# Seven block products for three of four slab pairs of the w_glu and p_ssm projections, with joins in one bank and gate products on GpSimd

**Profile.** The page is one execution under the profiler, slowest core; times in us unless marked ns, Lnnn a source line. Parts: engine busy times, 40 slices in busy tenths (PEclk is TensorE's granted clock), DMA queues, the critical chain, the costliest instruction groups (busy, mean ns, idle before and its releaser), DMA issues.

```text
span 1137.1 us, 20194 instructions
## 1 busy us (share of the span) xinstructions
PE 1122.3 (99%) x8160; PEld 1039.2 (91%) x8160; DVE 728.0 (64%) x1195; ACT 574.5 (51%) x1084; POOL 253.2 (22%) x211
## 2 busy tenths in 40 slices
PE   9999999999999999999999999999999999999997
PEld 8999999999779999998889988899889889989986
DVE  6465899997784645554774463574859438626845
ACT  6564666654797533344655342554237416614642
POOL 1066888871110000000000000000044025013203
PEclk9999999999999999999999999999999999999999
DMA  9453336455103543353556204214422323242152
GB/s 218 136 145 86 98 97 174 137 152 169 44 2 99 174 132 94 116 180 107 177 157 208 70 19 130 74 40 167 117 68 76 112 74 95 74 129 68 56 174 84
DMA packets 154141, 128.76 MB, mean 113 GB/s; under 512 B 15712, under 2 KB 127264, under 8 KB 153728
## 3 DMA queue, kind: packets, MB, share of 16 engines
q1 hardware_dynamic: 142560, 114.76, 34.4%
q10 hardware_dynamic: 11488, 12.70, 3.3%
HBM read 110.73 MB, written 16.84 MB: 112 GB/s over the span
## 4 chain that ended last, share of the span: by engine, by line
PE 82%; ACT 7%; DVE 4%; POOL 2%; issue 2%; ACTq 2%; DMA 1%; POOLq 0%; DVEq 0%
PE gp L2416 24%; PE gp L2822 13%; PE sp L2822 13%; PE gp L3140 6%; PE sp L3140 6%; PE gp L2899 4%; PE gp L2726 3%; PE gp L3093 2%; PE sp L3058 1%; ACT sc L1237 1%; PE sp L2726 1%; ACTq L1114 1%; PE sp L2929 1%; ACT raw L1050 1%; POOL raw L809 1%
## 5 line engine op out<-in xcount | busy, mean ns | idle before, releaser
L1663 DVE TENSOR_TENSOR wL<-wraw,wH 128x1024 fp32r<-128x1024 f32 x139 | 180.9, 1303 | 156.8 <-ACT wH L963 154.4
L963 ACT ACTIVATE wH<-wraw 128x1024 fp32r<-128x1024 f32 x139 | 146.4, 1054 | 202.6 <-PE sp L2822 46.0
L2416 PE MATMUL gp<-aH,wH 128*128 128x288 f32 (+2 forms) x800 | 173.5, 298 | 0.0
L2416 PE MATMUL gp<-aH,wL 128*128 128x288 f32 (+2 forms) x800 | 171.4, 296 | 0.0
L2416 PE MATMUL gp<-aL,wH 128*128 128x288 f32 (+2 forms) x800 | 171.2, 296 | 0.0
L911 POOL TENSOR_TENSOR comb<-wraw 128x512 f32<-128x512 f32 x12 | 16.3, 1355 | 645.2 <-DMA wraw<-in_w_ff 578.3
L2416 PEld LDWEIGHTS gp<-aH,wH 128*128 128x128 f32 x800 | 129.3, 189 | 1.9 <-issue 1.8
L2416 PEld LDWEIGHTS gp<-aL,wH 128*128 128x128 f32 x800 | 129.8, 189 | 0.0
L2416 PEld LDWEIGHTS gp<-aH,wL 128*128 128x128 f32 x800 | 129.8, 189 | 0.0
L2822 PE MATMUL gp<-wH,fH 128*128 128x512 f32 x208 | 81.2, 390 | 0.0
L2822 PE MATMUL gp<-wL,fH 128*128 128x512 f32 x208 | 80.9, 389 | 0.0
(11 more groups left out here) (549 smaller groups left out, 2839.7 us busy)
## 6 DMA issues: line engine op xcount, KB each, us to landing
wraw<-in_w_ff SPq DMA_DIRECT2D x64, 512.0 KB, 4.3
wraw<-in_w_in SPq DMA_DIRECT2D x36, 512.0 KB, 4.2
gates_scratch<-sq ACTq DMA_DIRECT2D x16, 288.0 KB, 2.2
gate<-gates_scratch SPq DMA_DIRECT2D x16, 288.0 KB, 4.2
wraw<-in_p_att SPq DMA_DIRECT2D x8, 512.0 KB, 4.2
wraw<-in_w_glu SPq DMA_DIRECT2D x8, 512.0 KB, 4.0
wraw<-in_p_ssm SPq DMA_DIRECT2D x8, 512.0 KB, 3.8
wraw<-in_w_out SPq DMA_DIRECT2D x8, 512.0 KB, 3.9
```

Source lines behind the costliest of these rows:

```text
L963: s_.activation(halves_of(t, j)[0][:], wraw[w][:], ACT.Copy).then_inc(wh_done, 1)
L1663: v.tensor_tensor(low[:], wraw[w][:], high[:], ALU.subtract).then_inc(wl_done, 1)
L2416: last = mm(gp[:, b + h, 0:n], w[:, k, :], y[:, k, c0:c0 + n], start=(k == 0 and w is wH[s] and y is xh), stop=(k == KT - 1 and w is wL[s]))
```

**Timings so far.**

| what | us |
|---|---|
| time, median of 3 runs (lowest to highest) | 1140.31 (1140.18 to 1142.34) |
| profiled execution, span | 1137.1 |
| TensorE busy (matmuls) | 1122.3 (99%) |
| VectorE busy | 728.0 (64%) |
| ScalarE busy | 574.5 (51%) |
| GpSimd busy | 253.2 (22%) |

**Task.**

```python
y_ssm = gelu(y_ssm + ssm_d * u)
y_ssm = y_ssm * sigmoid(y_ssm @ w_glu)                  # w_glu (1024, 1024)
mixed = sigmoid(g_s) * (y_ssm @ p_ssm) \
      + sigmoid(g_a) * (att @ p_att)                    # p_ssm, p_att (1024, 1024)
x = x + rmsnorm(mixed @ w_out)
...                                                     # cross-attention
h = rmsnorm(x)
x = x + rmsnorm(square(relu(h @ w_ff1)) @ w_ff2)        # w_ff1 (1024, 4096), w_ff2 (4096, 1024)
```

**Modification.** In w_glu and p_ssm, slabs 0 and 1 stay as they are; slabs 2 to 7 go as three pairs each, with seven products of 12 matmuls for a pair. The left operands are blocks of y (channels by tokens in 2x2 blocks) and sums of them (S1 to S4: GpSimd forms S1 and S3, VectorE S2 and S4), the right operands are blocks of the weight pair, three of them combinations from GpSimd (`zcomb`). T1's combination is written in place into the raw slab. Products accumulate onto one another in the same PSUM bank; ScalarE keeps copies of the bank after RA0, T2 and T1 (`keep`), and VectorE joins 11, 22 and 12 from them, while 21 is read straight from the bank by ScalarE. The same join replaces `sum_p16`, `sum_p165` and the joins of before in the feed-forward part. The product of y with the sigmoid and the product of p_ssm's pairs with their gate move from VectorE to GpSimd. Some loads are put at other places, two raw weight slots are added, and the transfers of the gates and of the memory rows are reordered. The core:

```diff
+        PRODUCTS = ("RA0", "RA1", "T2", "T1", "T3", "RB1", "T4")
+        OPERANDS = ("RA", "T2", "T1", "T3", "RB1", "T4")
+        TWINS = [t0 + 2 * p for t0 in (T_GLU, T_PSSM) for p in (1, 2, 3)] + \
+                [T_FF + 16 * q + 2 * p for q in range(1, QUARTERS) for p in range(4)]
...
-        PAIR_BANK = ((sp_[:, 2, 0:HT], sp_[:, 3, 0:HT], sp_[:, 1, 0:HT], gp[:, 0, 0:HT]),
-                     (sp_[:, 0, 0:HT], gp[:, 1, 0:HT], gp[:, 2, 0:HT], gp[:, 3, 0:HT]))
+        SPB = (sp_[:, 1, 0:HT], sp_[:, 2, 0:HT], sp_[:, 3, 0:HT])
+        GPB = (gp[:, 1, 0:HT], gp[:, 0, 0:HT], gp[:, 2, 0:HT])
+        def pair_bank(n):
+            return (SPB if number(n) % 2 else GPB) if n < 6 else (GPB if number(n) % 2 else SPB)
...
+            def z_sum_1(i):
+                g.tensor_tensor(timed(zsum["S1"]), z_block(0, 1), z_block(1, 1), ALU.add).then_inc(z13_ready, 1)
+            def z_sum_3(i):
+                g.tensor_tensor(timed((bS3, uS3)[i]), z_block(0, 0), z_block(0, 1), ALU.subtract).then_inc(z13_ready, 1)
+            def gate_ssm(j):
+                p, e = j // 2, j % 2
+                if p == 0:
+                    pool.wait_ge(evac_act, ACT_BEFORE[T_GLU] + j + 1)
+                    pool.wait_ge(sum_ready, 2)
+                else:
+                    pool.wait_ge(*((evac_act, ACT_BEFORE[T_GLU] + 2 + p) if e else (out21_done, p)))
+                y = by_time(z[:, j, :])
+                g.tensor_tensor(y, raw[:, e].rearrange("p (c s) -> p c s", s=SB), y, ALU.mult).then_inc(gated, 1)
...
+            def gate_out(p, e):
+                n = 2 + p
+                if e:
+                    pool.wait_ge(*join_at(n, "12"))
+                else:
+                    pool.wait_ge(*join_at(n, "11"))
+                    pool.wait_ge(out21_done, n + 1)
+                pool.wait_ge(gsig_ready, 8 + 2 * p + e + 1)
+                g.tensor_tensor(raw[:, e], raw[:, e], gate[:, e], ALU.mult).then_inc(gated, 1)
+            pool.wait_ge(in_h, IN_Y + 1)
+            pool.wait_ge(gemm_done, g_count(T_PATT + 1))
+            z_sum_1(0)
+            pool.wait_ge(gemm_done, g_count(T_GLU))
+            z_sum_3(0)
+            combine(0, ("T3", "T2"))
+            gate_ssm(0)
+            combine(0, ("T1", "T4"))
+            gate_ssm(1)
+            for p in (1, 2, 3):
+                if p > 1:
+                    gate_ssm(2 * p - 1)
+                    gate_ssm(2 * p - 2)
+                combine(p)
+            gate_ssm(7)
+            gate_ssm(6)
+            pool.wait_ge(gemm_done, g_count(T_PSSM))
+            pool.wait_ge(gated, 8)
+            z_sum_1(1)
+            z_sum_3(1)
+            for p in (1, 2, 3):
+                if p > 1:
+                    gate_out(p - 1, 1)
+                    gate_out(p - 1, 0)
...
+            def keep(n, name):
+                product, dst, bank, use = {"p1": ("RA0", p_1, 0, "11"), "p16": ("T2", p_16, 0, "12"), "p5": ("T1", p_5, 2, "22")}[name]
+                act.wait_ge(gemm_done, product_at(n, product))
+                if n:
+                    act.wait_ge(*join_at(n - 1, use))
+                s_.activation(dst[:], pair_bank(n)[bank], ACT.Copy).then_inc(kept, 1)
+            def out_21(n, kind):
+                act.wait_ge(gemm_done, product_at(n, "T4"))
+                if n < 3:
+                    act.wait_ge(gated, 2 * number(n))
+                elif n < 6:
+                    act.wait_ge(mixed_ready, 2 * number(n))
+                s_.activation(raw[:, 0, HT:TT], pair_bank(n)[0], kind).then_inc(out21_done, 1)
...
+            def out_11(n):
+                p = number(n)
+                dve.wait_ge(*kept_at(n, "p1"))
+                dve.wait_ge(gemm_done, product_at(n, "RA1"))
+                if n < 3:
+                    dve.wait_ge(gated, 2 * p)
+                elif n >= 6:
+                    dve.wait_ge(raw_ready, N_RAW + 8 * (1 + (n - 6) // 4) + 2 * p)
+                v.tensor_tensor(raw[:, 0, 0:HT], pair_bank(n)[1], p_1[:], ALU.add).then_inc(joined, 1)
+            def out_22(n):
+                p = number(n)
+                dve.wait_ge(*kept_at(n, "p5"))
+                dve.wait_ge(gemm_done, product_at(n, "T3"))
+                if n < 3:
+                    dve.wait_ge(gated, 2 * p)
+                elif n >= 6:
+                    dve.wait_ge(raw_ready, N_RAW + 8 * (1 + (n - 6) // 4) + 2 * p)
+                v.tensor_tensor(raw[:, 1, HT:TT], pair_bank(n)[0], p_5[:], ALU.add).then_inc(joined, 1)
+            def out_12(n):
+                dve.wait_ge(*kept_at(n, "p16"))
+                dve.wait_ge(gemm_done, product_at(n, "RB1"))
+                v.tensor_tensor(raw[:, 1, 0:HT], pair_bank(n)[2], p_16[:], ALU.add).then_inc(joined, 1)
+            def z_sums_24(i):
+                dve.wait_ge(z13_ready, 2 * i + 1)
+                dve.wait_ge(gemm_done, g_count((T_GLU, T_PSSM)[i]))
+                v.tensor_tensor(timed(zsum["S2"]), timed(zsum["S1"]), z_block(0, 0), ALU.subtract).then_inc(sum_ready, 1)
+                dve.wait_ge(sum_ready, 2 * i + 1)
+                v.tensor_tensor(timed(zsum["S4"]), z_block(1, 0), timed(zsum["S2"]), ALU.subtract).then_inc(sum_ready, 1)
...
+            def add_att(j):
...
+                v.tensor_tensor(m1[:, j, :], raw[:, j % 2], m1[:, j, :], ALU.add).then_inc(mixed_ready, 1)
...
-            def sum_p16(q, p):
-                dve.wait_ge(p1_ready, 4 * (q - 1) + p + 1)
-                dve.wait_ge(gemm_done, product_at(q, p, "T2"))
-                dve.wait_ge(evac_dve, DVE_BEFORE[T_FF] + 8 * q + 2 * p)
-                seq(v.tensor_tensor(p_16[:], PAIR_BANK[p % 2][1], p_1[:], ALU.add))
-            def sum_p165(q, p):
-                dve.wait_ge(gemm_done, product_at(q, p, "T1"))
-                if 4 * q + p > 4:
-                    dve.wait_ge(mid_ready, 8 * (q - 1) + 2 * p)
-                v.tensor_tensor(p_165[:], PAIR_BANK[p % 2][2], p_16[:], ALU.add).then_inc(mid_ready, 1)
...
+            def pair_products(n):
+                s, p, bank = stage(n), number(n), pair_bank(n)
+                xH, xL = ((bH, bL), (aH, aL), (bH, bL))[s]
+                lower, upper = slice(0, HT), slice(HT, TT)
+                turned = (xH, xL, 0, upper)
+                if s < 2:
+                    sums = {"T2": (zsH["S2"], zsL["S2"], 0, lower), "T1": (zsH["S1"], zsL["S1"], 0, lower),
+                            "T3": turned, "RB1": (zsH["S4"], zsL["S4"], 0, lower)}
+                else:
+                    sums = {"T2": (sumH[0], sumL[0], 0, lower), "T1": turned, "T3": (sumH[1], sumL[1], 0, lower),
+                            "RB1": (sumH[2], sumL[2], 0, lower)}
+                left = {"RA0": (xH, xL, 0, lower), "RA1": (xH, xL, 4, lower), "T4": (xH, xL, 4, upper), **sums}
+                dst = dict(zip(PRODUCTS, (bank[i] for i in (0, 1, 0, 2, 0, 2, 0))))
+                for name in PRODUCTS:
+                    operand = {"RA0": "RA", "RA1": "RA"}.get(name, name)
+                    pe.wait_ge(wl_done, operand_at(n, operand))
+                    if s < 2 and p == 1 and name in ("T2", "T1", "T3", "RB1"):
+                        pe.wait_ge(suml_done, 4 * s + {"T2": 1, "T1": 2, "RB1": 3, "T3": 4}[name])
+                    if name == "T2":
+                        pe.wait_ge(*kept_at(n, "p1"))
+                    if name == "T3":
+                        pe.wait_ge(*kept_at(n, "p16"))
+                    if name == "RB1":
+                        pe.wait_ge(*kept_at(n, "p5"))
+                    if name == "T4":
+                        pe.wait_ge(*join_at(n, "22"))
+                    i, k0, _ = operand_place(n, operand)
+                    k0 += 4 * (name == "RA1")
+                    yH, yL, kk, c = left[name]
+                    for k in range(4):
+                        for w, y in ((wH[i], yH), (wH[i], yL), (wL[i], yH)):
+                            last = mm(dst[name], w[:, k0 + k, :], y[:, kk + k, c],
+                                      start=(name in ("RA0", "RA1", "T1") and k == 0 and w is wH[i] and y is yH),
+                                      stop=(k == 3 and w is wL[i]), skip_group_check=True)
+                    last.then_inc(gemm_done, 1)
+            for j in range(2):
+                gemm(T_GLU + j, j, bH, bL, ((evac_dve, 8 + j - 1),), IN_Y if j == 0 else None)
+            pe.wait_ge(evac_dve, 8)
+            pair_products(0)
+            pe.wait_ge(evac_act, ACT_BEFORE[T_GLU] + 2)
+            pair_products(1)
+            pair_free(0)
+            pair_products(2)
+            for j in range(2):
+                gemm(T_PSSM + j, j, aH, aL, (join_at(1, "12"), (out21_done, 2)), IN_Y2 if j == 0 else None)
+            pair_free(2)
+            pair_products(3)
+            pe.wait_ge(evac_dve, DVE_BEFORE[T_WOUT])
+            pair_products(4)
+            pair_free(3)
+            pair_products(5)
```

(236 more changed lines are left out.)

637 lines of the change are left out of this document (329 added, 308 removed).

**Estimate beforehand.** TensorE was taken to bound w_glu and p_ssm; 9.4 us saved, less 4 at p_ssm's entry and 1.5 of stalls in the pairs, gave about 4 us faster: 1136 us, range 1130 to 1143.

**Effect.** New time over old: 1.0351, so slower.

| what | before | after |
|---|---|---|
| time, median in us (lowest to highest) | 1140.24 (1139.71 to 1142.34) | 1180.89 (1179.12 to 1182.77) |
| ratio, 95% interval | | 1.0351 (1.0336 to 1.0366) |
| span of the profiled execution | 1137.1 | 1178.5 |
| first matmul of w_glu to first matmul of w_out ("the stretch") | 394.59 to 496.99: 102.4 | 397.85 to 534.33: 136.5 |
| first matmul of w_out to the end | 640.1 | 644.2 |

The kernel became 3.5% slower. Of the 41.4 us that the span gained, 34.1 lie in the stretch, the two projections that the change rebuilds; 3.3 lie ahead of it, and 4.1 behind it, of which 2.7 are a wait of TensorE in w_out for a result of VectorE.

The account below looks back on a forecast made before the run.

Parts of the forecast that it names:

- The gain: w_glu and p_ssm: a pair takes 10.9 us with seven products, 12.5 before; six pairs remove 9.4 us.
- the budget of VectorE in a pair: p_ssm pair: VectorE's splits, joins, sums and cuts total 10.7 us, under TensorE's 10.9, no slack; w_glu about 10.
- The entry into p_ssm: After w_glu's last product: nearly 24 us of vector work against TensorE's 18.7; counted as 4 us lost.
- The strongest case on the other side: VectorE and GpSimd slow each other; pairs take 12.5 us or more, entry stalls remain: 1144 us; slower by over 0.2%: 0.18.
- Stalls from the order of joins: Inside the pairs, TensorE waits for a kept copy or join before T2, T3, RB1 and T4: 1.5 us.
- the feed-forward part would not move: Feed-forward part: seven products stay seven, TensorE is already dense, new joins only relieve VectorE: no change.

**Why the prediction was wrong.**

The forecast was 1136 us, 4 us faster, as 9.4 us of saved products less 4 us at the entry into p_ssm less 1.5 us of stalls in the pairs. The kernel took 1180.89 us. **The main cause is that VectorE and GpSimd hold each other up.** In what follows, the stretch is the time from the first matmul of w_glu to the first of w_out, 102.4 us before and 136.5 us after. The change gives GpSimd about 84 us of work in it, where it had none. An instruction of VectorE that reads two operands from SBUF mostly gets longer where one of GpSimd's runs beside it: of 18 splits of combined blocks the 8 with GpSimd beside them took 1.35 to 2.22 us, the 10 others 0.67 to 0.69. GpSimd's instructions get longer too. VectorE, with next to no time to spare, falls behind; ScalarE's queue, in which the copies stand that TensorE needs, waits for results of both engines; and TensorE waits for 34.3 us. With GpSimd's work in these two projections cut to slivers of a few columns and all else kept, the kernel took 1145.7 us. With additions put back on GpSimd whose results nothing uses, it took 1174.5 us. So 29.9 of the 34.1 us that the stretch gained are shown to go with GpSimd's work beside VectorE; how they divide into VectorE's longer instructions and late results of GpSimd is not separated, since in the last run slivers also stood behind the additions.

The Trainium skill, "SBUF — State Buffer", section "Who interferes with whom", states that a VectorE instruction with two SBUF inputs contends with a GpSimd instruction that reads SBUF, and that the port pair the two share is an exclusive lock. The traces agree: a 512-column split that took 0.68 us alone took 1.35 to 1.77 beside GpSimd's combinations (1.29 alone) and 1.8 to 2.2 beside its products, the longest near its own time plus that of one GpSimd instruction, while joins and products that read one operand from PSUM kept their 0.45 and 0.75 us.

Point by point:

- **The gain was right.** Six products of 12 matmuls fewer are 9.6 us at the 102.4 us that 768 matmuls took before. The 696 that are left would have taken 92.8 us; they took 136.5, of which 34.3 were waits. About 7 of the other 9 us are the clock: the granted clock of 50 us windows was 0.90 to 0.93, where it had been 1.00, and after waits of several us TensorE ran at 1.2 in place of 2.4 GHz for some us (0.50 in the 2.8 us behind the longest wait), with matmuls every 0.24 us. The forecast counted every matmul at the full rate.
- **The step that failed is the budget of VectorE in a pair**, 10.7 us under TensorE's 10.9. It saw rightly that nothing was to spare, but was made of durations with GpSimd idle or busy for part of the time (1.23, 0.84, 0.76 us), and then took 1.5 us for all stalls inside the pairs, which measured 22.6 us. The mean of 1.27 us for some 512-column splits of the feed-forward part, beside 0.84 for others, was the sign of the effect, and went into the rival only: in that quarter of the kernel before, such a split took 0.68 us alone and 1.72 to 1.79 beside a combination, so both means already had it in them. In the stretch, the split of RA, the raw block of 1024 columns, took 1.94 us on average, a combined block's 1.23, the cut of y 2.44 for 1.19. Against the run with GpSimd's work cut to slivers, six groups of VectorE alone are 35 us longer: 18 splits of combined blocks by 0.53 us, 8 cuts by 1.26, 12 splits of raw blocks by 0.37 (1.05 for 0.69), 6 low halves of sums by 0.63 (1.99 for 1.36), 5 of RA by 0.70 (1.94 for 1.24), 2 of S2 by 1.92 (4.10 for 2.18).
- **The entry into p_ssm was mis-sized, and in another place.** The forecast had 4 us of waiting for the sum S3, four products into p_ssm's first pair. TensorE waited 11.7 us already in the first slab, for cuts of y that took 9.3 us beside the GpSimd sums S1 and S3.
- **The strongest case on the other side was the right mechanism with a size far too small.** By it the two engines slow each other: it had each pair fall back to 12.5 us and the kernel at 1144 us; it treated the lengthening as a loss of the gain, not as a cost that can exceed it.
- **Stalls from the order of joins were also too small.** With GpSimd's work in slivers the stretch still took 106.6 us where 92.8 were due: 10.0 us of waits, 7.9 of them for copies of kept products. So even then the change gained nothing (1145.7 us against 1141.2 for the kernel before, run beside it). That this is the order of joins alone was not isolated; the copies stand in ScalarE's queue between results of other engines.
- **That the feed-forward part would not move was right.** With the change itself, the first matmul of w_ff1 to the end took 398.7 us, and 399.4 before. The 4.1 us lost behind the stretch were lost ahead of w_ff1, 2.7 of them in w_out as a wait for VectorE.
- **The move of the products to GpSimd is not the cause by itself.** With products and sums on VectorE the kernel took 1175.5 us: VectorE's other instructions became shorter by about as much as it took over, and waits of TensorE for kept copies rose from 19.8 to 29.1 us. The seven-product form brings the work (combinations, sums, splits of more blocks, joins), and the two engines do not do it side by side at the speed that each has alone. Whether another order of that work would fit was not tried.

**What to carry to other kernels.**

Do not count an idle GpSimd as free capacity where both engines read two operands from SBUF: its work takes time from VectorE too. In the kernel before, 44 additions on GpSimd raised VectorE's busy time from 51 to 73 of 100 us, and cost nothing only because that slack was there. So price a form that saves TensorE work by vector work with the durations that each engine has beside the other, per unit of TensorE time; counting the two engines as one is the cautious estimate that these runs suggest, not a law that they show. Where there is no slack, waits and the lowered clock behind them can cost several times the gain (here 43.7 us for 9.6). Read single instructions and not only means, since a mean can mix those that ran alone with those that did not. Before such a change, put work of the planned size, with results that nothing uses, on the second engine of the old kernel and read how long the first engine's instructions become.

**What the runs showed of the hardware.**

Additions on GpSimd with nobody waiting for them lengthened VectorE's 1024-column split from 1.23 to 2.06 us and took 1.85 us themselves, without any effect on the kernel's time (1140.1 us) where VectorE had been busy for half of the stretch; the same kind of load cost 28.8 us (1145.7 to 1174.5) where VectorE had little to spare, a part of it as waiting for slivers that stood behind the additions. So the lengthening by itself could not be seen in the time where the engine had slack. Not every instruction with two SBUF operands got longer: a 512-column split of the next projection's input kept its 0.68 us beside the additions.

GpSimd's strided sums of 1152 columns took 4.1 to 5.4 us, with VectorE busy beside them; on VectorE three of the four took 2.2 to 2.3 us, and the fourth, beside GpSimd's combinations, 3.3.
